# Modulation columns computed in the pauses, expert token rows obtained by turning columns back, and two quarters of each expert's first tile split a loop turn early

### What is the reference?

```python
ada = einsum('bd,lde->lbe', silu(c), ada_w) + ada_b
for i in range(2):
    sh_m, sc_m, g_m, sh_f, sc_f, g_f = split(ada[i], 6)
    h = rmsnorm(x, norm_mix_pre[i]) * (1 + sc_m) + sh_m
    y = s5_mixer(h, ...) if i == 0 else mla_attend(h, *shared_kv(x, c_act @ kv_ada_w + kv_ada_b, ...), ...)
    x = x + g_m * rmsnorm(y, norm_mix_post[i])
    h = rmsnorm(x, norm_ffn_pre[i]) * (1 + sc_f) + sh_f
    y = swiglu(h, w_gu, w_down) if i == 0 else moe_swiglu(h, router_w, w_gu, w_down)
    x = x + g_f * rmsnorm(y, norm_ffn_post[i])
# moe_swiglu: per expert, (silu(xb @ gate) * (xb @ up)) @ down, tokens sorted into blocks of 128
```

### What does the change do?

Ada tiles 10 and 11 go from batch 1 to batch 2, and all six tiles of batch 2 are now multiplied after the last output product of the mixer. Tiles 22 and 23 become a batch of their own, after the attention's output product. The gate row of layer 0's FFN is spread after the second up product of the FFN. The token rows are made by turning the modulated columns `hT` back with TensorE and copying them with ScalarE, instead of two VectorE operations a block. The split of each expert's first two quarters stands at the end of the loop body of the expert before (for the first one, after the modulation), the load of the Silu table after the split of quarters 2 and 3, and one more 2 MB tile is loaded after the last expert so that the last early split has something to read. The count of filler instructions on VectorE goes from 25 to 28.

```diff
--- before.py
+++ after.py
@@ -73,13 +73,13 @@
-ADA_BATCHES = [[0, 1, 2, 3], [4, 5, 6, 7, 8, 9, 10, 11], [24, 25, 26, 27], [12, 13, 14, 15, 16, 17],
-               [18, 19, 20, 21, 22, 23]]
+ADA_BATCHES = [[0, 1, 2, 3], [4, 5, 6, 7, 8, 9], [24, 25, 26, 27, 10, 11], [12, 13, 14, 15, 16, 17],
+               [18, 19, 20, 21], [22, 23]]
 ADA_ORDER = [t for batch in ADA_BATCHES for t in batch]
 ADA_AT = [sum(map(len, ADA_BATCHES[:i + 1])) for i in range(len(ADA_BATCHES))]
-ADA_COLS = [0, 1, 2, 3, 4]
-
-ACT_PAD, DVE_PAD = 20, 25
+ADA_COLS = [0, 1, 3, 4, 5, 6]
+
+ACT_PAD, DVE_PAD = 20, 28
 MAGIC = 12582912.0
 TWO_PI = 6.283185
 INV_2PI = 0.15915494309189535
@@ -115,9 +115,8 @@
     tiles = [("ada", t, WCOLS, t) for t in range(4)]
     tiles += [("w_in", i, WCOLS, i) for i in range(2)]
-    tiles += [("ada", t, WCOLS, 2 + t % 2) for t in range(4, 12)]
+    tiles += [("ada", t, WCOLS, 2 + t % 2) for t in range(4, 10)]
     tiles += [("w_out", i, WCOLS, i) for i in range(4)]
-    mixed = [("ada", t, WCOLS, 4 + i % 3) for i, t in enumerate(range(24, 28))]
     late = [("ffn_" + kind, g, WCOLS // (1 + (kind == "dn" and 2 * g + 2 > F_GROUPS)))
             for kind, g in tile_order(F_GROUPS)]
     late += [("ada", t, WCOLS) for t in ADA_BATCHES[3]]
@@ -127,11 +126,12 @@
     late.append(("uqr", 0, 3 * 512))
     late.append(("uqn", 0, 3 * D))
     late += [("ada", t, WCOLS) for t in ADA_BATCHES[4]]
+    late += [("ada", t, WCOLS) for t in ADA_BATCHES[5]]
     late += [("wo", i, WCOLS) for i in range(2)]
     late = [(w, i, c, m % SLOTS) for m, (w, i, c) in enumerate(late)]
-    for at, m in ((3, 0), (5, 1), (6, 2)):
-        mixed.insert(at, late[m])
-    return tiles + mixed + late[3:]
+    mixed = [("ada", 24 + i, WCOLS, 4 + i) for i in range(3)] + late[0:2]
+    mixed += [("ada", 10, WCOLS, 2), ("ada", 27, WCOLS, 3), ("ada", 11, WCOLS, 4)]
+    return tiles + mixed + late[2:]
@@ -395,6 +395,8 @@
                     expert_tiles(j, e)
                 with sp.Else():
                     sp.nop()
+            sp.wait_ge(S("tile_used"), IN_ORDER[-1] + 2 - SLOTS + E_TILES * n_items)
+            sp.dma_start(tile(N0), a["e_gu"][0, 0, :, :]).then_inc(S(f"tile_loaded{SLOT[N0]}"), 16)
             for b in range(TB):
                 sp.wait_ge(S("result"), b + 1)
                 sp.dma_start(out[b * P:(b + 1) * P, :], x[:, b * D:(b + 1) * D]).then_inc(S("stored"), 16)
@@ -601,8 +603,6 @@
             squares("ffn0", cols(x, 0, D), cols(hsT, 0, D), "residual_pool", 1)
             normed("ffn0")
-            act.wait_ge(S("gates"), 2)
-            act.activation(cols(zz, 0, D), psum[:, 4 * BANK:6 * BANK], ACT.Copy).then_inc(S("gate_row"), 1)
             act.wait_ge(S("modulation"), 1)
             modulate("ffn0", 8, A_SHF, hT)
             for k in range(KD):
@@ -652,7 +652,8 @@
                                    ACT.Copy).then_inc(S(tag + "_hi"), 1)
                 if blocks_ == 1:
-                    part("gu", 0)
+                    part("gu", 0, 2, 4)
+                    act.activation(silu_tab, cols(ones, 0), ACT.Silu)
                     gated_result(j)
                 else:
                     ada_rows(2, 7)
@@ -660,6 +661,9 @@
                 silu(0)
                 part("gu", 2, 0, 2)
                 silu(1)
+                if blocks_ == 2:
+                    act.wait_ge(S("gates"), 2)
+                    act.activation(cols(zz, 0, D), psum[:, 4 * BANK:6 * BANK], ACT.Copy).then_inc(S("gate_row"), 1)
                 turned(0)
                 part("gu", 2, 2, 4)
                 for g in range(groups):
@@ -736,12 +740,20 @@
             ada_rows(4, 6)
             squares("mix1p", psum[:, 4 * BANK:6 * BANK], cols(hsT, 0, D), *tile_done(AT["wo", 1]),
                     psum[:, 6 * BANK:8 * BANK])
+            ada_rows(5, 3)
             squares("ffn1", cols(x, 0, D), cols(xn, 0, D), "residual_pool", 3)
             normed("ffn1")
             act.wait_ge(S("modulation"), 4)
             modulate("ffn1", 32, 48 + A_SHF, hT)
-            act.wait_ge(S("top_gap"), 1)
-            act.activation(cols(gg, 0, TB), cols(gg, 0, TB), ACT.Exp).then_inc(S("gap_exp"), 1)
+            split(Q_EXP, N0, 2)
+            act.activation(cols(tab_junk, 15), cols(ones, 0), ACT.Exp)
+            for b in range(TB):
+                act.wait_ge(S("tokens_turned"), b + 1)
+                act.activation(cols(xn, b * D, D), psum[:, (4 + 2 * b) * BANK:(6 + 2 * b) * BANK], ACT.Copy
+                               ).then_inc(S("tokens"), 1)
+                if b == 0:
+                    act.wait_ge(S("top_gap"), 1)
+                    act.activation(cols(gg, 0, TB), cols(gg, 0, TB), ACT.Exp).then_inc(S("gap_exp"), 1)
             def item_tokens(j):
@@ -761,8 +773,8 @@
             n_items = act.value_load(reg_i[0:1, 0:1], min_val=EXPERTS, max_val=ITEMS)
             with act.Fori(0, ITEMS) as j:
                 with act.If(j < n_items):
-                    act.activation(silu_tab, cols(ones, 0), ACT.Silu)
                     swiglu("e", 1, E_GROUPS, e_hi, e_sg, expert_tile, Q_EXP, j)
+                    split(Q_EXP, N0, 2, j + 1)
                 with act.Else():
                     act.nop()
             gated_result(n_items)
@@ -797,14 +809,16 @@
                 pool.tensor_tensor(cols(x, 0, D), cols(x, 0, D), cols(src, 0, D), ALU.add
                                    ).then_inc(S("residual_pool"), 1)
-            modulation(1, ((8, A_SCF, V_FFNPRE),), ((0, A_GM, V_MIXPOST), (1, A_GF, V_FFNPOST)))
+            modulation(1, ((8, A_SCF, V_FFNPRE),), ((0, A_GM, V_MIXPOST),))
             residual_sum(0)
-            modulation(2, ((24, A_KV + 8, V_KVNORM),), ())
+            modulation(2, ((24, A_KV + 8, V_KVNORM),), ((1, A_GF, V_FFNPOST),))
             residual_sum(1)
             modulation(3, ((16, 48 + A_SCM, V_MIXPRE + 8),), ((2, 48 + A_GM, V_MIXPOST + 8),))
-            modulation(4, ((32, 48 + A_SCF, V_FFNPRE + 8),), ((3, 48 + A_GF, V_FFNPOST + 8),))
+            modulation(4, ((32, 48 + A_SCF, V_FFNPRE + 8),), ())
             residual_sum(2)
+            modulation(5, (), ((3, 48 + A_GF, V_FFNPOST + 8),))
             pool.wait_ge(S("logits"), 2)
+            pool.wait_ge(S("tokens_turned"), 2)
             pool.memset(acc[:, :], 0.0).then_inc(S("acc_zeroed"), 1)
@@ -1294,6 +1308,8 @@
             normed("ffn1")
             dve.wait_ge(S("modulation"), 4)
             modulate("ffn1", 32, 48 + A_SHF, hT)
+            ada_cols(5, 4)
+            split(Q_EXP, N0, 2, last=False)
             def item_tokens(j):
@@ -1310,13 +1326,6 @@
                     dve.tensor_scalar(cols(pm, b * P, P), iota, posj[:, col], None, ALU.is_equal
                                       ).then_inc(S("places_of_item"), 1)
                     dve.tensor_copy(cols(gate_t, b), gj[:, col]).then_inc(S("places_of_item"), 1)
-
-
-            dve.wait_ge(S("rows"), 2)
-            for b in range(TB):
-                dve.wait_ge(S("turned"), 4 * len(TURNED))
-                link(dve.tensor_tensor(cols(xn, b * D, D), cols(xn, b * D, D), psum[:, 4 * BANK:6 * BANK], ALU.mult))
-                link(dve.tensor_tensor(cols(xn, b * D, D), cols(xn, b * D, D), psum[:, 6 * BANK:8 * BANK], ALU.add))
             dve.wait_ge(S("logits"), 2)
@@ -1414,6 +1423,7 @@
             with dve.Fori(0, ITEMS) as j:
                 with dve.If(j < n_items):
                     swiglu("e", 1, E_GROUPS, e_h, e_hi, e_lo, e_sg, expert_tile, Q_EXP, j)
+                    split(Q_EXP, N0, 2, j + 1, last=False)
                     dve.memset(tmp8, 0.0)
                 with dve.Else():
                     dve.nop()
@@ -1639,9 +1649,7 @@
             pe.wait_ge(S("u_in"), SLABS)
             pe.nop().then_inc(S("tile_used"), 1)
             v(3)
-            ada(1, 7, 10)
             y(0)
-            ada(1, 7, 11)
             y(1)
             y(2)
             y(3)
@@ -1655,10 +1663,8 @@
                 if i >= 2:
                     pe.wait_ge(S("z_gated"), TB * (i - 1))
                 up_product(Q_OUT + 4 * i, Z_BANKS[i % 2], s_hi, s_lo, T, 0, 0 if i == 0 else None)
-                ada(2, 7, *((), (24,), (), (25,))[i])
+            ada(2, 7, *ADA_BATCHES[2])
             pe.wait_ge(S("z_gated"), 4 * TB)
-            gates(1, 4)
-            ada(2, 7, 26, 27)
             turned("ffn0", xn)
             def swiglu(tag, blocks_, groups, x_hi, x_lo, width, h_, h_hi, h_lo, q0, j):
@@ -1709,6 +1715,9 @@
                 else:
                     ada_turn(2, 6)
                 up(1)
+                if blocks_ == 2:
+                    pe.wait_ge(S("modulation"), 2)
+                    gates(1, 4)
                 turn(0)
                 if blocks_ == 1:
                     pe.wait_ge(S("added"), 4 * (j + 1))
@@ -1847,11 +1856,11 @@
             pe.wait_ge(S("modulation"), 3)
             gates(2, 6)
             for s in range(len(STEPS)):
-                ada(4, 6, *((), (18,), (19,), (20,), (), (22,))[s])
```

(19 more changed lines are left out.)

### Where does the old version spend its time?

The page is one execution under the profiler, slowest core; times in us unless marked ns, Lnnn a source line. Parts: engine busy times, 40 slices in busy tenths (PEclk is TensorE's granted clock), DMA queues, the critical chain, the costliest instruction groups (busy, mean ns, idle before and its releaser), DMA issues.

```text
span 1627.1 us, 24229 instructions
## 1 busy us (share of the span) xinstructions
PE 1542.2 (95%) x8374; PEld 1199.7 (74%) x8374; DVE 1251.2 (77%) x1645; ACT 1016.1 (62%) x1278; POOL 16.0 (1%) x20
## 2 busy tenths in 40 slices
PE   4998989999999789999999999999999999999996
PEld 2766678887664478878887887887887887887885
DVE  7984455544433389989989989989989998998997
ACT  4704544444222258778877877877877877887884
POOL 0000000000000100000000000000000000000000
PEclk9999999999989989999999999999999999999999
DMA  9676564445843648979888987997897987997860
GB/s 394 249 304 285 236 264 174 156 176 196 337 169 144 270 155 354 373 306 360 350 339 330 372 337 307 376 359 304 352 377 288 379 349 293 375 373 294 351 251 26
DMA packets 34018, 475.26 MB, mean 292 GB/s; under 512 B 4016, under 2 KB 4144, under 8 KB 4912
## 3 DMA queue, kind: packets, MB, share of 16 engines
q1 hardware_dynamic: 33968, 474.57, 73.6%
HBM read 473.51 MB, written 1.05 MB: 292 GB/s over the span
## 4 chain that ended last, share of the span: by engine, by line
PE 82%; DVE 9%; issue 3%; ACT 2%; DVEq 0%; ACTq 0%
PE psum L1490 22%; PE psum L1492 22%; PE psum L1491 22%; DVE w_lo L1070 4%; PE psum L1901 2%; PE psum L1868 2%; PE psum L1685 2%; PE psum L1456 2%; PE psum L1545 1%; PE psum L1739 1%; PE psum L1759 1%; DVE hT L1406 1%; PE psum L1583 1%; PE psum L1601 1%; PE psum L1610 1%
## 5 line engine op out<-in xcount | busy, mean ns | idle before, releaser
L1070 DVE TENSOR_TENSOR w_lo<-ring,w_hi 128x1024 fp32r<-128x1024 f32 x754 | 903.7, 1223 | 165.7 <-ACT w_hi L563 143.3
L563 ACT ACTIVATE w_hi<-ring 128x1024 fp32r<-128x1024 f32 x754 | 795.7, 1065 | 259.4 <-PE psum L1492 259.0
L1490 PE MATMUL psum<-w_hi,xe_hi 128*128 128x512 f32 x896 | 357.5, 399 | 12.7 <-DVE w_lo L1070 12.7
L1491 PE MATMUL psum<-w_hi,xe_lo 128*128 128x512 f32 x896 | 355.0, 396 | 0.0
L1492 PE MATMUL psum<-w_lo,xe_hi 128*128 128x512 f32 x896 | 354.7, 396 | 0.0
L1490 PEld LDWEIGHTS psum<-w_hi,xe_hi 128*128 128x128 f32 x896 | 168.6, 188 | 56.9 <-DVE w_lo L1070 17.2
L1492 PEld LDWEIGHTS psum<-w_lo,xe_hi 128*128 128x128 f32 x896 | 168.7, 188 | 40.9
L1491 PEld LDWEIGHTS psum<-w_hi,xe_lo 128*128 128x128 f32 x896 | 168.8, 188 | 39.7
L1490 PE MATMUL psum<-w_hi,e_hi 128*128 128x512 f32 x448 | 185.4, 414 | 0.0
L1492 PE MATMUL psum<-w_lo,e_hi 128*128 128x512 f32 x448 | 177.5, 396 | 0.0
L1491 PE MATMUL psum<-w_hi,e_lo 128*128 128x512 f32 x448 | 176.8, 395 | 0.0
(11 more groups left out here) (331 smaller groups left out, 1378.8 us busy)
## 6 DMA issues: line engine op xcount, KB each, us to landing
ring<-in_e_gu SPq DMA_DIRECT2D x112, 2048.0 KB, 9.4
ring<-in_e_dn SPq DMA_DIRECT2D x56, 2048.0 KB, 7.8
ring<-in_ada SPq DMA_DIRECT2D x28, 2048.0 KB, 8.7
ring<-in_ffn_gu SPq DMA_DIRECT2D x11, 2048.0 KB, 9.7
ring<-in_ffn_dn SPq DMA_DIRECT2D x5, 2048.0 KB, 7.8
ring<-in_w_out SPq DMA_DIRECT2D x4, 2048.0 KB, 13.1
ring<-in_w_in SPq DMA_DIRECT2D x2, 2048.0 KB, 16.3
ring<-in_wo SPq DMA_DIRECT2D x2, 2048.0 KB, 8.4
```

Source lines behind the costliest of these rows:

```text
L563: act.activation(w_hi[qn % 4][:, :], tile(n, i * QUARTER, QUARTER), ACT.Copy).then_inc(S("w_hi"), 1)
L1070: ins = dve.tensor_tensor(w_lo[qn % 4][:, :], tile(n, i * QUARTER, QUARTER), w_hi[qn % 4][:, :], ALU.subtract)
L1490: pe.matmul(dst, hi, w_hi[qn % 4][:, o:o + BANK], start=first, stop=False)
L1491: pe.matmul(dst, lo, w_hi[qn % 4][:, o:o + BANK], start=False, stop=False)
```

### What were the times without the change?

| | |
|---|---|
| median of 3 runs | 1629.57 us (1628.37 to 1631.4) |
| the profiled execution | 1628.94 us, its span 1627.1 us |
| TensorE matmul (PE) | 1542.2 us busy, 95% |
| VectorE (DVE) | 1251.2 us, 77% |
| ScalarE (ACT) | 1016.1 us, 62% |
| chain that ended last | PE 82%, DVE 9%, issue 3%, ACT 2% |
| read from HBM | 473.51 MB, 292 GB/s over the span |

### What was predicted before the run?

The prediction took TensorE to bound the kernel. Its terms, 8 + 3.5 + 1 + 3.7 + 2 + 2 - 0.9, gave 19.3 us saved of 1629.6: 1610.5 us, 8 times in 10 between 1603 and 1620.

### Faster or slower?

About level: a run takes 0.39% less time than it did.

Over 20 executions of each, the changed kernel took 1623.04 us (median) and the kernel before 1630.65 us; the ratio is 0.9961, with a 95% interval of 0.995 to 0.9971, or some 6.4 us of 1630. Single executions of either kernel spread over more than 10 us, with the mean granted clock of TensorE: the changed kernel from 1618.96 us (clock 0.985) to 1630.63 us (0.977).

The account below looks back on a forecast made before the run.

Parts of the forecast that it names:

- VectorE should run 1.1 us ahead at each change of expert, 8 us off the loop: Expert loop: the early split takes the table load out of the chain at each change of expert, saving 8 us.
- 3.5 us off the start of the first expert: First expert: two quarters lie ready when its tokens do, saving 3.5 us of TensorE's 4.8 us wait for w_lo.
- 1 us off the way to the router: Before the router: four VectorE operations of about 1.2 us leave, two early w_lo operations step in; 1 us is left.
- 3.7 us off the mixer's output product: Mixer's output product, bounded by TensorE: two ada tiles of 1.85 us each leave it, saving 3.7 us.
- 2 us off the scan: Scan's stage: two ada tiles leave, but there are other waits, so 2 of 3.7 us are saved.
- The pause after the mixer comes out even: Pause after the mixer: four more tiles, transposes about 2 us late but falling from 3.87 to about 2 us; net zero.
- The gate row costs 0.9 us in the FFN: FFN: the gate row moved there now costs 0.9 us, the one loss in the sum.
- 2 us off attention: Attention: two ada tiles leave, where they partly filled waits, saving 2 us.

### Why was the forecast right in direction and wrong in size?

**Main cause of what was measured.** The kernel is faster by 6.4 us of 1630 (ratio 0.9961), and the largest part that the change itself made is two modulation tiles that left the attention steps for the pause behind attention's output product. With those two put back alone the ratio to the kernel before was 0.9993, and the attention steps took 29.8 us instead of 26.7. The pause kept its length (10.37 us with and without them), so these 3.1 us were a net gain. The output product of the mixer and the turn of the first expert gave another 2.3 us each; the dense FFN and the way from the router to the first dispatch took back 2.3 and 2.6. At equal clock some 3 us of the 6.4 are left, and the rest goes with a higher granted clock. The expert loop, from which the largest part of the forecast was to come, gave nothing: a turn took 128.38 us before and 128.53 us after.

**"VectorE should run 1.1 us ahead at each change of expert, 8 us off the loop."** This is the step that failed, 8 of the 19.3 us forecast. It took idle time at the head of the turn (a table load of 1.24 us in the chain) as time that disappears when splits stand ahead of the load. Other limits stood ready to take its place. A quarter can only be split when TensorE has given its buffer back, which happens as it finishes the last down products. The load moved from before the first quarter to before the third, because ScalarE gets one at the first activation of the loop body, and VectorE, which had idled 1.66 us once, idled 0.29, 0.18 and 1.13 us instead (1.60 in all). With all four quarters ahead of the load, 0.88 us came out in the open on VectorE, most likely the jump back to the head of the loop, and a turn took 128.60 us. What does set the turn is VectorE's run of work there: with 0.81 us of the gated result cut out of it, the turn fell by 0.70 us, to 127.83. The second table load that the change brings was no loss: with one load a turn it stayed at 128.63 us.

**"3.5 us off the start of the first expert."** Right: the first product follows the dispatch after 6.93 us instead of 10.30, and with the early split undone after 10.21.

**"1 us off the way to the router."** Wrong in sign: from the transposes to the first dispatch it took 16.68 us, 2.64 us more. The forecast counted VectorE's operations and not what the two spread rows did for TensorE: they filled the pause before the transposes. Without them TensorE was idle 6.80 us and ran at half clock, the transposes in 3.78 us instead of 2.25 and the router's products in 5.08 instead of 3.71. These two come to 2.9 us, more than the whole 2.64. The granted clock was 0.76 over 21 us around the transposes, from 0.85. Six profiled kernels without the rows took 3.78 to 3.86 us for the transposes; the two with the rows, the kernel before and one with moved tiles but rows kept, took 2.25 us, and the whole stretch took 14.0 and 14.1 us. The Trainium skill, "TensorE: Matmul & The Clock Gate", section "Part 1: The HAM clock gate", puts idle at 1.2 GHz and sustained work at 2.4 GHz; the trace agrees, with the transposes' time 1.7 times as long after the idle. The VectorE operations taken off were worth little: from the end of the router's products to the dispatch it took 6.68 us instead of 6.85, as VectorE had been only 1.1 us late for those products and now waits 0.84 us for an Exp behind ScalarE's copy of the tokens. The 16 extra transposes (3.65 us) ran while VectorE picks the experts, where TensorE had waited 3.34 us, so turning the columns back came out about even by itself.

**"3.7 us off the mixer's output product."** Mis-sized: 2.3 us. Only one of the two tiles lay between its products; the other stood behind the last and so already in the pause. **"2 us off the scan."** Nothing that can be seen. Seven profiled kernels with the tiles moved reached the output product at 140.5 to 144.1 us, 142.5 in the mean, and the kernel before at 142.4; there TensorE waits for ScalarE's GELU and stands idle twice, 1.93 and 2.86 us in the changed kernel, with no cause shown. The three filler instructions that the change adds on VectorE ahead of this product were not tried alone; one of the seven kernels does without them, and its 143.7 us lies inside that range.

**"The pause after the mixer comes out even."** Nearly: it is 0.9 us shorter. It took three more tiles and not four, and lost the gate row (2.05 us there); one tile waits 1.01 us for its load, and the transposes are back at full clock (1.97 us instead of 3.86). **"The gate row costs 0.9 us in the FFN."** Mis-sized: 1.95 us, since it is 16 matmuls and not 8, and the FFN grew by 2.3 us in all.

**"2 us off attention."** Too little: 4.6 us between the two profiles, 3.1 us of it the tiles' own and 1.06 us from a tile that ran partly at half clock before (2.98 us instead of 1.92).

**The clock.** The forecast allowed for no chance in it. In a stretch before attention, 28.8 us before against 24.6 after, for the same 117 matmuls at a clock of 0.82 and 1.00, the difference is as large as any term of the sum. It did not follow the change: of seven profiled kernels with the moved tiles five had the short stretch and two the long one. Over all executions with a clock on record its mean rose from 0.9801 to 0.9821, and at equal clock the gain is 2.5 us (four executions of the changed kernel at 0.979 to 0.981) or 3.0 us (a straight line through all). Whether the change makes the higher clock more likely, or how, is left open; no run here separates it.

### What carries over to other kernels?

Idle time in the chain is worth what the next limit leaves of it: before counting it, list what else must be over by then (here a buffer given back, a table load that moves to the loop body's first activation, most likely the jump back of the loop) and the work of the engine that the others wait for, and shorten that. Work taken off TensorE pays where it has no waits, as between attention's steps, and is no gain where it filled them. Work that fills a pause may be holding the clock up for what comes next (2.25 us or 3.8 us here for the same 16 transposes). Where single executions differ by 10 us with the clock, compare stretches at equal clock.

### What was not expected of the hardware?

- With all four quarters split at the end of the loop body, VectorE stood idle for 0.88 us between the memset of 0.07 us that closes the body (at 842.34) and its next operation (at 843.28), where the waits named a releaser that had long been done. It is taken for the jump back of the loop; no run shows it apart from the condition and the waits computed there.
- ScalarE gets a table load at the first activation of a loop body even when that is a plain Copy: 1.28 us, with no drain to be seen beside it (an activation ends at 828.04 us, the load starts at 828.05 us and the next activation at 829.34 us).
- In all eight profiled kernels, the 16 transposes behind attention's output product took 2.25 us where two spread rows (32 matmuls) stood ahead of them and 3.78 to 3.86 us where TensorE was idle for 6.8 us or more.
- The same 117 matmuls took 24.6 or 28.8 us from one profiled execution to the next, and one kernel's executions ranged from 1618.96 to 1630.63 us with a mean granted clock of 0.985 to 0.977.
